# One opening stage for loads and first shift and scale, and gate and up products of SwiGLU in seven half-size products

**Profiler page.** One profiled execution on the slowest core, in us unless ns is written; L12 is line 12 of the kernel. 1 busy time (PEld: TensorE's weight loads), 2 busy tenths in 40 slices (PEclk: granted clock), 3 DMA queues, 4 the chain that ended last, 5 costly groups with the idle time before them and its releaser, 6 DMA issues. The chain is left out here.

```text
span 3481.4 us, 53142 instructions
## 1 busy us (share of the span) xinstructions
PE 3203.1 (92%) x23706; PEld 1919.2 (55%) x23706; DVE 913.5 (26%) x1990; ACT 586.0 (17%) x1294; POOL 225.4 (6%) x198
## 2 busy tenths in 40 slices
PE   6999998789999999989988999999898888888998
PEld 3777776543322333254666544444554777777887
DVE  0200012421110111014055144420312555552560
ACT  1010011310000000022044200000202343442100
POOL 0000000000000000000022100000000313221000
PEclk8999998889999999979988899999798999989999
DMA  9667753139998889932001133333221000004340
GB/s 382 242 236 301 306 212 115 38 142 371 376 367 348 338 348 377 385 158 73 24 2 72 62 120 122 121 121 121 87 74 49 24 14 24 14 3 171 121 157 13
DMA packets 86263, 576.97 MB, mean 166 GB/s; under 512 B 9488, under 2 KB 13584, under 8 KB 18192
## 3 DMA queue, kind: packets, MB, share of 16 engines
q1 hardware_dynamic: 82576, 568.27, 41.5%
q10 hardware_dynamic: 3456, 5.24, 0.4%
HBM read 567.19 MB, written 6.29 MB: 165 GB/s over the span
## 5 line engine op out<-in xcount | busy, mean ns | idle before, releaser
L261 PE MATMUL ps<-H,ring 128*128 128x256 f32 (+1 forms) x3600 | 1056.6, 456 | 16.8 <-ACT H L528 8.9
L261 PEld LDWEIGHTS ps<-H,ring 128*128 128x128 f32 x3600 | 693.4, 194 | 385.4 <-issue 318.5
L261 PE MATMUL ps<-W,ring 128*128 128x256 f32 (+1 forms) x1488 | 468.4, 476 | 10.4 <-DVE W L2617 8.0
L1472 PE MATMUL ps<-ring,W 128*32 128x512 f32 (+1 forms) x2816 | 474.1, 596 | 1.7 <-ACT H L1532 1.7
L261 PEld LDWEIGHTS ps<-W,ring 128*128 128x128 f32 x1488 | 284.0, 192 | 198.2 <-issue 171.6
L1472 PEld LDWEIGHTS ps<-ring,W 128*32 128x32 f32 (+1 forms) x2816 | 136.6, 123 | 288.1 <-issue 285.5
L1496 PE MATMUL ps<-ring,W 128*64 128x512 f32 (+1 forms) x1408 | 240.1, 598 | 0.0
L1751 DVE SCALAR_TENSOR_TENSOR W<-ps,vec,W 128x189 f32<-128x189 f32 (+3 forms) x396 | 173.3, 438 | 14.0
L3138 POOL TENSOR_TENSOR ring<-ring 128x512 f32<-128x512 f32 x96 | 124.7, 1316 | 530.9 <-DVE ring L3162 464.0
L1496 PEld LDWEIGHTS ps<-ring,W 128*64 128x64 f32 (+1 forms) x1408 | 65.0, 123 | 169.3 <-issue 169.3
L1579 DVE TENSOR_TENSOR H<-ps,H 128x256 f32<-128x256 f32 x66 | 28.0, 425 | 363.2 <-ACT H L1523 363.2
(11 more groups left out here) (398 smaller groups left out, 2732.4 us busy)
## 6 DMA issues: line engine op xcount, KB each, us to landing
ring<-weights SPq DMA_DIRECT2D x528, 1024.0 KB, 7.2
rkv<-W ACTq DMA_DIRECT2D x16, 256.0 KB, 2.0
ring<-rkv SPq DMA_DIRECT2D x8, 512.0 KB, 3.5
X<-tokens SPq DMA_DIRECT2D x1, 2048.0 KB, 8.0
ring<-rw_tiles SPq DMA_DIRECT2D x8, 256.0 KB, 4.0
const<-constants SPq DMA_DIRECT2D x1, 1168.0 KB, 10.3
rkv<-W ACTq DMA_DIRECT2D x8, 128.0 KB, 1.9
ring<-rkv SPq DMA_DIRECT2D x8, 128.0 KB, 3.7
```

Source lines behind the costliest of these rows:

```text
L261: mm = pe.matmul(out(o), lhsT=k.ring[:, k.slot(at), p * P:(p + 1) * P], rhs=rhs(kk), start=kk == 0, stop=kk == kt - 1)
L1472: mm = pe.matmul(ps[at:at + n, r, :], lhsT=moe.Hg[:, kt, FIRST * e + first:FIRST * e + first + n], rhs=w[e][:, kk * WIDE:(kk + 1) * WIDE], ...
```

**Timings so far.**

- time, median of 3 runs: 3481.76 us (3478.88 to 3484.6)
- profiled execution's own time: 3483.19 us
- its span: 3481.4 us
- granted TensorE clock, mean (share of full): 0.939
- PE, PEld, DVE, ACT busy: 3203.1, 1919.2, 913.5, 586.0 us
- gate and up matmuls of the first SwiGLU, 190 to 380 us (L261, `ps<-H,ring`, 128x256): 157.8 us busy, 704 records
- their weight loads (PEld): 133.6 us busy, 704 records
- DMA share of 16 engines: 20 to 40, 80 to 120, 190 to 360 us: 1.01, 0.65, 0.73
- granted clock in the same stretches: 0.74, 1.00, 0.98

**Task.**

```python
D_MODEL, SEQ, D_FF = 1024, 256, 2816

def ada_params(c, w, b):
    mod = jax.nn.silu(c) @ w + b
    shift, scale, gate = jnp.split(mod, 3, axis=-1)
    return shift[:, None, :], scale[:, None, :], gate[:, None, :]

def modulated_residual(x, c, g, w_mod, b_mod, fn):
    shift, scale, gate = ada_params(c, w_mod, b_mod)
    h = rms_norm(x, g) * (1 + scale) + shift
    return x + gate * fn(h)

def short_conv_mixer(h, w_in, conv_w, w_out):
    b_gate, c_gate, u = jnp.split(h @ w_in, 3, axis=-1)
    ...

def swiglu(h, w_gate, w_up, w_down):
    return (jax.nn.silu(h @ w_gate) * (h @ w_up)) @ w_down
```

**Modification.** The two first stages become one, which loads vectors, the latents' tokens and the constants used first between the ring's units, and runs 8 of the 12 units of the first modulation (shift and scale). The other 4 (its gate) are woven into the conv input stage, which also loads the context tokens and the other constants behind its last refill and waits for them. In SwiGLU, unit 0 stays as it was; in units 1 to 21 the gate and up tiles (2 x 2: gate or up, first or second half of the 1024 inputs) and the tokens (2 x 2: half of the inputs, half of the tokens) are multiplied in seven products of 4 tiles x 128 tokens with sums of weights and tokens by VectorE, instead of eight. Cut to its core:

```diff
@@ Plan @@
+            if kind == 0 and 1 <= u < seven:
+                self.product[u] = n
+                n += 7
+                self.unit_done.append(n)
+                continue
...
+def stage_start(k, ada, rms):
+    nc = k.nc
+    p = Plan([], ada.units)
+    vec_in = k.shared("vectors_in", 0)
     with nc.Block() as block:
         @block.sync
         def _(sp):
-            sp.dma_start(k.vec[:, :], k.a["vectors"]).then_inc(k.dma.sem, 16)
-            sp.dma_start(k.X[:, :, :], k.a["tokens"]).then_inc(k.dma.sem, 16)
-            sp.dma_start(k.const[:, :], k.a["constants"]).then_inc(k.dma.sem, 16)
-            for u in range(RING):
+            def unit(u):
                 sp.dma_start(k.ring[:, u, :], k.a["weights"][u]).then_inc(k.w_in[u], 16)
+            sp.dma_start(k.vec[:, :], k.a["vectors"]).then_inc(vec_in.sem, 16)
+            unit(0)
+            sp.dma_start(k.X[:, :, LAT], k.a["tokens"][:, :, LAT]).then_inc(k.dma.sem, 16)
+            unit(1)
+            sp.dma_start(k.const[:, 0:3 * P], k.a["constants"][:, 0:3 * P]).then_inc(k.dma.sem, 16)
+            sp.dma_start(k.const[:, 17 * P:NCONST], k.a["constants"][:, 17 * P:NCONST]).then_inc(k.dma.sem, 16)
+            for u in range(2, RING):
+                unit(u)
+            refill(k, sp, p.unit_done, ada.units)
+            sp.wait_ge(vec_in.sem, 16)
             sp.wait_ge(k.dma.sem, 48)
...
+        @block.tensor
+        def _(pe):
+            pe.wait_ge(k.dvel.sem, 3)
+            for v in range(ada.units):
+                ada.unit(pe, v, v)
...
@@ stage_conv_in @@
             refill(k, sp, unit_done, len(p.order))
+            sp.dma_start(k.X[:, :, CTX], k.a["tokens"][:, :, CTX]).then_inc(k.dma.sem, 16)
+            sp.dma_start(k.const[:, 3 * P:17 * P], k.a["constants"][:, 3 * P:17 * P]).then_inc(k.dma.sem, 16)
+            sp.wait_ge(k.dma.sem, k.dma.at(32))
@@ block1 @@
-    first, second, third, fourth = ada1(k, 6), ada1(k, 6), ada1(k, 6), ada1(k, 7)
+    first, second, third, fourth = ada1(k, 6, 4), ada1(k, 6, 8), ada1(k, 6), ada1(k, 7)
...
-    modulate_alone(k, first, rms)
+    stage_start(k, first, rms)
     finish_ada1(k, first, 0)
     stage_conv_in(k, second, norm1(k, 0, rms))
-    finish_ada1(k, second, 1)
+    finish_ada1(k, second, 1, late=0)
@@ Seven @@
+class Seven:
+    P1, P6, P7, P5, P2, P4, P3 = range(1, 8)
+    FIRST, SEVENTH, FIFTH, SIXTH = 0, 1, 2, 3
+    def __init__(self, k, plan, B, n, at, done):
+        self.k, self.plan, self.h, self.done = k, plan, n // 2, done
+        h = self.h
+        self.B = lambda a, b: B[:, 4 * a - 4:4 * a, h * b - h:h * b]
+        free = [at]
+        def take(columns):
+            free[0] += columns
+            return k.W[:, free[0] - columns:free[0]]
+        self.T = [None] + [take(4 * h).rearrange("p (k t) -> p k t", k=4) for _ in range(4)]
+        self.S = [take(4 * WIDE).rearrange("p (s n) -> p s n", s=4) for _ in range(2)]
+        self.x1, self.u2, self.u3, self.c12 = ([take(h), take(h)] for _ in range(4))
+        self.up = [take(n), take(n)]
+    def quarter(self, u):
+        w = self.k.ring[:, self.k.slot(self.plan.at(u)), :]
+        return lambda a, b: w[:, WIDE * (2 * a + b - 3):WIDE * (2 * a + b - 2)]
+    def bank(self, b):
+        return self.k.ps[:, b, 0:self.h]
+    def product_done(self, eng, u, n):
+        eng.wait_ge(self.k.mm.sem, self.k.mm.at(self.plan.product[u] + n))
+    def products(self, pe, u, first_free, sums_done):
+        k, S, T, B, done = self.k, self.S[u % 2], self.T, self.B, self.done
+        A = self.quarter(u)
+        place = self.plan.at(u)
+        def product(a, b, bank, start, stop):
+            for kk in range(4):
+                mm = pe.matmul(self.bank(bank), lhsT=a[:, kk * P:(kk + 1) * P], rhs=b[:, kk, :], start=start and kk == 0,
+                               stop=stop and kk == 3, skip_group_check=True)
+            mm.then_inc(k.mm.sem, 1)
+        after = lambda name, u: pe.wait_ge(k.dve.sem, k.dve.at(done[name, u]))
+        pe.wait_ge(k.w_in[k.slot(place)], k.landed(place))
+        first_free(u)
+        product(A(1, 1), B(1, 1), self.FIRST, True, False)
+        sums_done(u)
+        product(S[:, 1, :], T[2], self.SIXTH, True, True)
+        after("C21", u - 1)
+        product(S[:, 2, :], T[3], self.SEVENTH, True, False)
+        after("C12", u - 1)
+        product(S[:, 0, :], T[1], self.FIFTH, True, False)
+        pe.wait_ge(k.act.sem, k.act.at(done["x1", u]))
+        product(A(1, 2), B(2, 1), self.FIRST, False, True)
+        after("U3", u)
+        product(A(2, 2), T[4], self.SEVENTH, False, True)
+        after("C22", u)
+        product(S[:, 3, :], B(2, 2), self.FIFTH, False, True)
+    def copy_first(self, act, u):
+        self.product_done(act, u, self.P1)
+        act.activation(self.x1[u % 2], self.bank(self.FIRST), ACT.Copy).then_inc(self.k.act.sem, 1)
+    def tokens(self, dve):
+        k, T, B, done = self.k, self.T, self.B, self.done
+        dve.tensor_tensor(T[1], B(1, 2), B(1, 1), ALU.subtract).then_inc(k.dve.sem, 1)
+        dve.tensor_tensor(T[3], B(2, 2), B(1, 2), ALU.subtract).then_inc(k.dve.sem, 1)
+        dve.wait_ge(k.dve.sem, k.dve.at(done["T1", 0]))
+        dve.tensor_tensor(T[2], B(2, 2), T[1], ALU.subtract).then_inc(k.dve.sem, 1)
+        dve.wait_ge(k.dve.sem, k.dve.at(done["T2", 0]))
+        dve.tensor_tensor(T[4], B(2, 1), T[2], ALU.subtract).then_inc(k.dve.sem, 1)
+    def sums(self, dve, u):
+        k, S, done = self.k, self.S[u % 2], self.done
+        A = self.quarter(u)
+        place = self.plan.at(u)
+        dve.wait_ge(k.w_in[k.slot(place)], k.landed(place))
+        if u >= 3:
+            self.product_done(dve, u - 2, self.P3)
+        dve.tensor_tensor(S[:, 0, :], A(2, 1), A(2, 2), ALU.add).then_inc(k.dve.sem, 1)
+        dve.tensor_tensor(S[:, 2, :], A(1, 1), A(2, 1), ALU.subtract).then_inc(k.dve.sem, 1)
+        dve.wait_ge(k.dve.sem, k.dve.at(done["S1", u]))
+        dve.tensor_tensor(S[:, 1, :], S[:, 0, :], A(1, 1), ALU.subtract).then_inc(k.dve.sem, 1)
+        dve.wait_ge(k.dve.sem, k.dve.at(done["S2", u]))
+        dve.tensor_tensor(S[:, 3, :], A(1, 2), S[:, 1, :], ALU.subtract).then_inc(k.dve.sem, 1)
+    def early(self, dve, u):
+        k, done, h = self.k, self.done, self.h
+        self.product_done(dve, u, self.P6)
+        dve.wait_ge(k.act.sem, k.act.at(done["x1", u]))
+        dve.tensor_tensor(self.u2[u % 2], self.bank(self.SIXTH), self.x1[u % 2], ALU.add).then_inc(k.dve.sem, 1)
+        dve.wait_ge(k.dve.sem, k.dve.at(done["U2", u]))
+        self.product_done(dve, u, self.P7)
+        dve.tensor_tensor(self.u3[u % 2], self.bank(self.SEVENTH), self.u2[u % 2], ALU.add).then_inc(k.dve.sem, 1)
+        dve.wait_ge(k.dve.sem, k.dve.at(done["U3", u]))
+        self.product_done(dve, u, self.P5)
+        dve.tensor_tensor(self.up[u % 2][:, h:2 * h], self.bank(self.FIFTH), self.u3[u % 2], ALU.add).then_inc(k.dve.sem, 1)
+    def late(self, dve, u):
+        k, h = self.k, self.h
+        self.product_done(dve, u, self.P4)
+        dve.tensor_tensor(self.up[u % 2][:, 0:h], self.bank(self.SEVENTH), self.u2[u % 2], ALU.add).then_inc(k.dve.sem, 1)
+        self.product_done(dve, u, self.P3)
+        dve.tensor_tensor(self.c12[u % 2], self.bank(self.FIFTH), self.u2[u % 2], ALU.add).then_inc(k.dve.sem, 1)
@@ stage_swiglu @@
...
-            gemm(k, pe, down0, KD, lambda kk: k.H[:, kk, LAT], lambda o: k.ps[:, o % 4, 0:S], before, signals,
+            gemm(k, pe, 2, KD, lambda kk: k.H[:, kk, LAT], lambda o: k.ps[:, o, 0:S], lambda o: None, signals,
                  plan=p, ada=ada, ready=pre.ready)
 
+            def first_free(u):
+                pe.wait_ge(k.act.sem, k.act.at(done["first", u - 1]))
+
+            def sums_done(u):
+                pe.wait_ge(k.dve.sem, k.dve.at(done["S4", u] if u > 1 else done["T4", 0]))
+            for u in range(1, KF):
+                seven.products(pe, u, first_free, sums_done)
+                for place, v in p.beside(u):
+                    ada.unit(pe, place, v)
+
...
             pre.scalar(act)
-            for f in range(KF):
-                act.wait_ge(k.mm.sem, k.mm.at(out_done[2 * f]))
-                if f >= 2:
-                    act.wait_ge(k.dve.sem, k.dve.at(f - 1))
-                act.activation(sil[:, f % 2, :], k.ps[:, (2 * f) % 4, 0:S], ACT.Silu).then_inc(k.act.sem, 1)
+            h = S // 2
+
+            def second_half(u):
+                act.wait_ge(k.dve.sem, k.dve.at(done["C12", u]))
+                act.activation(sil[:, u % 2, h:S], seven.c12[u % 2], ACT.Silu).then_inc(k.act.sem, 1)
+
+            act.wait_ge(k.mm.sem, k.mm.at(out_done[0]))
+            act.activation(sil[:, 0, :], k.ps[:, 0, 0:S], ACT.Silu).then_inc(k.act.sem, 1)
+            for u in range(1, KF):
+                seven.copy_first(act, u)
+                if u > 1:
+                    second_half(u - 1)
+                seven.product_done(act, u, seven.P2)
+                if u >= 2:
```

(141 more changed lines are left out.)

**After the run.** The edit hardly moved the run time (-0.36%).

| | before | after |
|---|---|---|
| time, median | 3481.76 us (5 runs, 3478.34 to 3484.6) | 3467.04 us (5 runs, 3465.66 to 3469.44) |
| ratio, 95% interval | | 0.9964, 0.9953 to 0.9974 |
| profiled execution's own time, its span | 3483.19, 3481.4 us | 3467.63, 3465.8 us |
| PE, PEld, DVE, ACT busy | 3203.1, 1919.2, 913.5, 586.0 us | 3187.6, 1926.9, 995.0, 593.5 us |

A forecast was written before the change was run, and what follows sets the result against it. The prediction took the start as bound by waiting for data and the gate and up products by TensorE. Start net -2 us and SwiGLU net -15 us gave 3481.8 - 17 = 3465 us, range 3452 to 3476.

The forecast's parts named there:

- Start: Ahead of the conv matmuls: 5.9 units' worth of data fall away at 2.49 us each, -14.5 us.
- Four modulation units moved beside the conv products: Conv input stage: the four units come back there at 1.92 us for two, +3.8 us.
- Wait for context tokens and constants at the end of the conv input stage: Conv input stage's end: nearly five units' worth must land, about 12 us, past VectorE's tail, +8 us.
- A colder clock behind the longer gap and one small operation: Behind the wait at the conv input stage's end: one more small operation and a colder clock, +1 us.
- Seven products: SwiGLU gate and up: 56 records, 6.3 us a unit, against 32 x 224 ns = 7.2 us; 21 units, -19 us.
- VectorE stalls and the last combination: SwiGLU: TensorE stalls only in units without a modulation pair, and the last unit's combination is on the path, +4 us.
- the forecast's way to a slower kernel: SwiGLU: weight loads of 190 ns each make a unit 10.6 us, kernel near 3555 us; slower 0.06.

**Why the prediction was right in its sum and wrong in its terms.**

Forecast was 3465 us (3452 to 3476); 3467.04 was measured. The main cause of the outcome is the seven products in SwiGLU: with that part of the change alone the kernel took 3467.16 us against 3481.84, and with the new start alone 3483.93. In the timelines SwiGLU is 13.9 us shorter. The terms, one by one:

- Start, -14.5 us for 5.9 units' worth of data less ahead of the conv matmuls (5.9 x 2.49 us is 14.7): 54.55 became 39.78 us, -14.8. The mechanism is right, the stretch was bound by DMA at one unit per 2.49 us, but data are 13.5 us of it: the last modulation unit of the start was reached at 28.30 instead of 41.79 us. The other 1.3 us are a term that the forecast did not have. Before, SyncE issued refills until 45.47 us, 1.7 us past TensorE's last matmul there, and ScalarE's next copy came at 45.89; after, SyncE was done at 30.63, 0.4 us past, and the copy came at 31.15.
- Four modulation units moved beside the conv products, +3.8 us: from first conv matmul to the last modulation matmul 97.1 became 100.8 us, +3.7. That is right in this trace, and partly luck. A pair takes 1.85 us and, where it splits two units in a row, another 0.19 us (2 x 7.10 against 14.01 us), so two more pairs are 4.1 us; the first 64 conv records took 15.5 us instead of 15.9 and gave 0.4 back. In the three other kernels with the new start the stretch took 101.7 to 101.8 us, +4.6 to +4.7.
- Wait for context tokens and constants at the end of the conv input stage, +8 us: the mechanism was right, the size was off. VectorE ended at 143.92 and the copy after the stage began at 155.00 us, 11.1 us where there had been 0.3: +10.8. The forecast let nearly five units' worth land in 12 us, which would end 8.6 us past VectorE; the last piece landed 154.5 - 140.6 = 13.9 us after TensorE's last matmul. The amount was right (5.0 MB), the rate was not kept: 396 to 434 GB/s up to 147.0 us, but 347 from 147.0 to 150.0 and 178 in the last 2.3 us; why was not tried. SyncE issued the two loads for 4.2 us, until 145.27, and the DMA share was 0.97 or more all that time and until 152.2 us, so nothing shows that the issue held the data back. The Trainium skill, "DMA: Bandwidth & Descriptors", section "Queues, rings and completion order", has each DMA engine consume its descriptors in ring order. This trace agrees as far as its landings tell: the refills landed 7.0 us after their issue (median of three), the tokens behind them after 11.2 us and the constants behind those after 12.9 us. Moving only the wait one stage on gave 3455.86 us, and issuing the loads ahead of the refills 3457.29 us; so about 10 to 11 us of the change were thrown away here.
- A colder clock behind the longer gap and one small operation, +1 us: wrong in sign. From the out product's first matmul to the first gate matmul it took 34.5 us instead of 36.0. Its mean granted clock rose from 0.88 to 0.94 although TensorE's idle time at the end of the stage before had grown from 4.28 to 15.04 us. With that gap short again the stretch took 34.6 us (5.47 us, wait moved one stage on) and 35.2 us (4.28 us, loads issued ahead of the refills), and 36.0 us with the old start and the new SwiGLU. The gap's length is not what sets it; what does was not tried. The one more small operation is 0.2 us: from the copy to the out product it took 3.89 us instead of 3.70.
- Seven products, 21 x (7.2 - 6.3) = -19 us: this is the step that failed most. It compared an average with a pace. 224 ns a record came from 157.8 us / 704, which holds the first unit at a granted clock of 0.76 and the hand-overs to modulation pairs, about 0.1 us each; 112 ns was the bare pace of a run of half-size products. The hand-overs stayed. Between the same neighbours the timelines show 7.10 against 6.45 us for a single unit between two pairs and 14.01 against 12.71 us for two in a row: 0.65 us a unit, 21 x 0.65 = 13.7 us, and the whole stretch from the first gate to the first down matmul went from 186.4 to 172.5 us. At full pace 16 records of 256 columns come in 3.455 us, 216 ns each, so 32 are 6.91 us and an eighth of them would be 0.86 us. The difference is a surcharge of half-size products, whose records come in 112 ns, not 108: 56 x 3.8 ns = 0.21 us. Made as eight half-size products without sums, gate and up cost 7.34 us a unit and the kernel 3484.02 us against 3481.02.
- VectorE stalls and the last combination, +4 us: wrong. No idle time of TensorE shows in any of the 21 units, and the last unit's combination is hidden behind a modulation pair. VectorE was busy 4.1 us a unit where 5 were forecast (41.13 us for ten units, 202 to 280 us), as its sums of 0.69 us start 0.60 us apart. The margin was thin all the same: in the second of two units in a row the last sum ended 0.06 us before the weight loads of the product that waits for it.

So SwiGLU came to -13.9 us where -15 was said, as a gain overrated by 5 us and a cost of 4 us that was not there nearly cancel; the start came to -1.6 us in the timelines where -2 was said, as a wait underrated by 2.8 us was made up by a clock that was warmer, not colder. That the sum was met so well is luck in both parts. That weight loads would hold each record to 190 ns, the forecast's way to a slower kernel, did not happen: single loads last 186 to 192 ns in the trace, but one starts every 112 ns. The Trainium skill, "TensorE: Matmul & The Clock Gate", section "LDWEIGHTS (loading the stationary operand)", puts the time of a weight load at its columns / 1.2 in ns; 107 ns for 128 columns is an estimate from that. The loads of this trace last longer, 186 to 192 ns, and the measured length decides; only their pace of 112 ns is near the estimate. That the loads are what keeps half-size products from 108 ns was not tried by itself.

**What to carry to other kernels.**

A load that is moved off the start must not be waited for at the next meeting of all engines: wait for it where its data is first read, or issue it before the queue fills with refills; here that was worth 10 to 11 us of the 14.8 won. When a change alters the size of matmuls, compare the pace of the two sizes in the same kind of stretch, unit against unit with the same neighbours, and not an average with a pace. Replacing one product in eight by sums paid 0.65 us a unit of 6.91 here, with VectorE's sums hidden beside the matmuls; read the margin from the time between the last sum and the weight loads of the product that waits for it, and wait for each sum only where it is used.

**What the runs showed of the hardware.**

- Weight loads of 128 x 128 float32 that last 186 to 192 ns overlap each other and the matmuls: between 218.3 and 224.7 us of the changed kernel PEld is busy 6.37 and PE 6.40 of 6.40 us, with one record per 112 ns.
- The issue of a DMA took SyncE 0.56 us for the context tokens and 3.64 us for the constants behind three refills, and 0.42 us each for all tokens and all constants at the start of the kernel before, where nothing but the vectors was ahead. Whether the work queued ahead or the shape of the transfer makes the difference was not tried. With the wait moved away, this issue alone still held the stage 1.2 us.
- Two large VectorE sums in a row start 0.60 us apart where each lasts 0.69 us; a sum that reads the one before starts 0.72 us after it.
